# Writing the low part of a weight chunk over its raw words, and giving the slot back when TensorE has used the chunk

### What does this kernel compute?

```
h    = layer_norm(concat(meta, x))
proj = h @ w_in + b_in                         # 1024 x 7168: Q, K, V, conv GLU, gates
o    = diff_attention(q, k, v)                 # 8 heads, two softmax maps each, block-causal
y    = (sig(gA) * (o @ w_attn_proj) + sig(gC) * conv_module(c)) @ w_out + b_out
h    = layer_norm(alpha * h + y)
q    = h @ peer_wq                             # 8 heads x 256
s    = q . subkeys ; top 16 of 128 twice, then top 16 of 256 -> experts e, gate
act  = gelu(h @ peer_u[e]) ; f = (gate * act) @ peer_v[e]
out  = layer_norm(alpha * h + f)
```

### Which lines change?

The low part no longer has slots of its own. VectorE writes `raw - high` over the raw words, and the slots that held low parts become further slots for transfers. A slot is now given back when TensorE has used the chunk, whether it was split or not, so SyncE waits on `used` alone and no longer on `lo_made`. There are 10 spots up to chunk 63, 14 from 64 to 95, 9 in `peer_u` and 11 in `peer_v`; the high slots stay as they were (6, then 5). A chunk takes the spot whose last chunk is the oldest. `LENT` gives the spots that lie over other data a pretended last chunk, so that they come into use later: 18 to 21 at chunk 67, and 16 and 17 at chunk 233. The wait for `at_o` moves with them from chunk 64 to chunk 67.

```diff
-RAWS = [(0, 1, 2, 3), (18, 19, 20, 21, 0, 1, 2, 3), (0, 1, 2, 3), (0, 1, 2, 3, 16, 17)]
+SPOTS = [(0, 1, 2, 3, 10, 11, 12, 13, 14, 15), (0, 1, 2, 3, 10, 11, 12, 13, 14, 15, 18, 19, 20, 21),
+         (0, 1, 2, 3, 10, 11, 12, 13, 14), (0, 1, 2, 3, 10, 11, 12, 13, 14, 16, 17)]
 HIGHS = [(4, 5, 6, 7, 8, 9)] * 2 + [(4, 5, 6, 7, 8)] * 2
-LOWS = [(10, 11, 12, 13, 14, 15)] * 2 + [(10, 11, 12, 13, 14)] * 2
+LENT = {16: C_V - 1, 17: C_V - 1, 18: C_FILL + 16, 19: C_FILL + 16, 20: C_FILL + 16, 21: C_FILL + 16}
...
-            r, h, l = raws[(i - RUNS[use]) % len(raws)], his[split % len(his)], los[split % len(los)]
-            self.raw.append(r), self.hi.append(h), self.lo.append(l)
+            r = min(SPOTS[use], key=lambda x: last.get(x, -1))
+            h = min(HIGHS[use], key=lambda x: last.get(x, -1))
+            self.raw.append(r), self.hi.append(h), self.lo.append(r)
...
+            in_values = min(i for i in range(CHUNKS) if ring.raw[i] >= 18)
             for i in range(CHUNKS):
-                if i == C_ATTN:
+                if i == in_values:
                     sp.wait_ge(at_o, HEADS)
                 if ring.raw_before[i] is not None:
-                    before, was_raw = ring.raw_before[i]
-                    sp.wait_ge(lo_made if was_raw else used, ring.made[before] if was_raw else before + 1)
+                    sp.wait_ge(used, ring.raw_before[i] + 1)
                 sp.dma_start(raw(i), chunk_source(i)).then_inc(raw_in[ring.raw[i]], 16)
```

More of the change, by code:

```diff
@@ L90, in __init__ @@
         self.raw_before, self.parts_before = [], []
-        last, loads = {}, {}
+        last, loads = dict(LENT), {}
         for i in range(CHUNKS):
             use = len([x for x in RUNS if x <= i]) - 1
-            raws, his, los = RAWS[use], HIGHS[use], LOWS[use]
-            first = RUNS[use] if use != 1 else 0
-            split = i - first - len([x for x in WHOLE if first <= x < i])
-            r, h, l = raws[(i - RUNS[use]) % len(raws)], his[split % len(his)], los[split % len(los)]
-            self.raw.append(r), self.hi.append(h), self.lo.append(l)
+            r = min(SPOTS[use], key=lambda x: last.get(x, -1))
+            h = min(HIGHS[use], key=lambda x: last.get(x, -1))
+            self.raw.append(r), self.hi.append(h), self.lo.append(r)
             self.made.append(len([x for x in range(i + 1) if x not in WHOLE]))
-            self.raw_before.append(last.get(r, (C_V - 1, False) if r in (16, 17) else None))
+            self.raw_before.append(last.get(r))
             self.parts_before.append(last.get(h))
-            last[r] = (i, i not in WHOLE)
+            last[r] = i
             if i not in WHOLE:
-                last[h], last[l] = (i, False), (i, False)
+                last[h] = i
             loads[r] = loads.get(r, 0) + 1
@@ L854, in high @@
                     if ring.parts_before[i] is not None:
-                        act.wait_ge(used, ring.parts_before[i][0] + 1)
+                        act.wait_ge(used, ring.parts_before[i] + 1)
                     nc.scalar.activation(hi(i), raw(i), ACT.Copy).then_inc(hi_made, 1)
```

### Where does the old version spend its time?

The page is one execution under the profiler, slowest core; times in us unless marked ns, Lnnn a source line. Parts: engine busy times, 40 slices in busy tenths (PEclk is TensorE's granted clock), DMA queues, the critical chain, the costliest instruction groups (busy, mean ns, idle before and its releaser), DMA issues.

```text
span 942.3 us, 11144 instructions; the slowest of 8 cores (923.0 to 942.3 us)
## 1 busy us (share of the span) xinstructions
PE 846.4 (90%) x3951; PEld 651.4 (69%) x3951; DVE 704.7 (75%) x1139; ACT 574.8 (61%) x934; POOL 20.3 (2%) x41
## 2 busy tenths in 40 slices
PE   3799998989999959887999889998989899999996
PEld 2687876887877748655863367776767687777775
DVE  5786206775887457876789678887887799999997
ACT  3763215544778567554841178787877677777774
POOL 1030000000000030000000000000000000000000
PEclk9999999999999989998999999999999999999998
DMA  8830202347001074589779888887888999999995
GB/s 253 259 96 10 86 0 88 115 146 211 2 26 64 1 244 136 162 285 325 255 227 277 263 267 277 256 262 255 265 256 258 322 333 326 335 325 325 337 331 193
DMA packets 55063, 199.16 MB, mean 211 GB/s; under 512 B 6386, under 2 KB 6546, under 8 KB 54880
## 3 DMA queue, kind: packets, MB, share of 16 engines
q1 hardware_dynamic: 51984, 188.31, 62.4%
q0 software_dynamic: 3024, 10.14, 3.8%
HBM read 197.89 MB, written 0.52 MB: 211 GB/s over the span
## 4 chain that ended last, share of the span: by engine, by line
PE 35%; DMA 28%; DVE 16%; issue 13%; ACT 6%; POOL 1%; SPq 0%; DVEq 0%; POOLq 0%
DMA raw<-in_v 13%; DMA raw<-in_u 11%; DVE part L1180 10%; PE ps L474 8%; PE ps L476 8%; PE ps L475 8%; ACT part L856 4%; PE ps L495 4%; PE ps L542 2%; DMA raw<-in_weights 2%; ACT hot L1119 1%; DMA sub<-in_subkeys 1%; PE ps L591 1%; DMA identity<-in_identity 1%; PE ps L524 1%
## 5 line engine op out<-in xcount | busy, mean ns | idle before, releaser
L1180 DVE TENSOR_TENSOR part<-raw,part 128x1024 fp32r<-128x1024 f32 x314 | 377.7, 1221 | 104.2 <-ACT part L856 101.8
L856 ACT ACTIVATE part<-raw 128x1024 fp32r<-128x1024 f32 x314 | 327.1, 1055 | 156.0 <-DMA raw<-in_weights 63.0
L474 PE MATMUL ps<-part,hT 128*128 128x512 f32 (+1 forms) x352 | 144.5, 411 | 6.4 <-DVE part L1180 5.0
L476 PE MATMUL ps<-part,hT 128*128 128x512 f32 (+1 forms) x352 | 141.0, 400 | 0.0
L475 PE MATMUL ps<-part,hT 128*128 128x512 f32 (+1 forms) x352 | 140.9, 400 | 0.0
L474 PE MATMUL ps<-part,c_hi 128*128 128x512 f32 x256 | 104.4, 408 | 10.7 <-DVE c_lo L1609 7.8
L475 PE MATMUL ps<-part,c_hi 128*128 128x512 f32 x256 | 100.8, 394 | 0.0
L476 PE MATMUL ps<-part,c_lo 128*128 128x512 f32 x256 | 100.5, 393 | 0.0
L474 PE MATMUL ps<-part,h1T_hi 128*128 128x512 f32 x228 | 95.0, 417 | 4.7 <-DVE part L1180 3.6
L476 PE MATMUL ps<-part,h1T_lo 128*128 128x512 f32 x228 | 90.9, 399 | 0.0
L475 PE MATMUL ps<-part,h1T_hi 128*128 128x512 f32 x228 | 90.8, 398 | 0.0
(11 more groups left out here) (248 smaller groups left out, 1097.5 us busy)
## 6 DMA issues: line engine op xcount, KB each, us to landing
raw<-in_u SPq DMA_DIRECT2D x128, 512.0 KB, 5.1
raw<-in_v SPq DMA_DIRECT2D x128, 512.0 KB, 6.9
raw<-in_weights SPq DMA_DIRECT2D x96, 512.0 KB, 5.7
xin<-in_x POOLq DMA_DIRECT2D x6, 512.0 KB, 5.0
xin<-in_x SPq DMA_DIRECT2D x2, 512.0 KB, 7.7
qk_bias<-in_qk_bias POOLq DMA_DIRECT2D x2, 512.0 KB, 9.6
tg<-in_gate_bias POOLq DMA_DIRECT2D x4, 256.0 KB, 4.2
sub<-in_subkeys POOLq DMA_DIRECT2D x1, 1024.0 KB, 10.3
```

Source lines behind the costliest of these rows:

```text
L474: nc.tensor.matmul(dst, w_hi, x_hi, start=first, stop=False)
L476: return nc.tensor.matmul(dst, w_lo, x_hi, start=False, stop=last)
L856: nc.scalar.activation(hi(i), raw(i), ACT.Copy).then_inc(hi_made, 1)
L1180: nc.vector.tensor_tensor(lo(i), raw(i), hi(i).bitcast(F32), ALU.subtract).then_inc(lo_made, 1)
```

### What were the times without the change?

| | us |
|---|---|
| median of 3 runs (lowest, highest) | 942.18 (934.24, 972.07) |
| the profiled execution | 944.08 |
| its span, core 6, the slowest | 942.3 |
| spans of the other cores | 923.0 to 939.3 |
| TensorE busy, core 6 | 846.4 (90%) |
| VectorE busy | 704.7 (75%) |
| ScalarE busy | 574.8 (61%) |
| moved from HBM | 197.89 MB, 211 GB/s over the span |

### What was expected?

The loop of transfer, high part, low part and next transfer was taken to bound peer_u, full DMA peer_v. Gains of 24+8+13.5+1.5+2+2+3.5 = 54.5 us, taken off 944.1 or 942.2, gave 889 us, range 872 to 920.

### Faster or slower?

The kernel now needs 5.3% less time.

| | before | after |
|---|---|---|
| median of 10 runs each, us | 941.82 (934.24 to 972.07) | 890.46 (888.75 to 893.73) |
| ratio after / before, 95% interval | | 0.947 (0.945 to 0.949) |
| span of the slowest core, profiled | 942.3 (core 6) | 889.4 (core 2) |
| span of core 6 | 942.3 | 885.6 |

The kernel is 5.3% faster; 889 was forecast. In some executions of either kernel a few cores are granted a lower clock and the time is some per cent longer; the ratio leaves out those where this is over about 1.5%.

A forecast was written before the change was run, and what follows sets the result against it.

The forecast's parts named there:

- The loop of raw slots bounds U: peer_u, chunks 132 to 223: four raw slots, each awaiting an earlier low part, hold chunks to 1.82 us at least, 2.02 observed.
- Writing in place costs nothing: VectorE's low split written over its input: stays at 1.22 us, cost 0, other bound 31 us.
- The new loop doesn't bind: peer_u with transfers waiting for chunk i-9: one turn 10.6 us for nine chunks, 1.18 us each, so not limiting.
- U takes 162 us: peer_u, chunks 132 to 223: 162 us instead of 186, floor 155; gain 24 us (0 to 31).
- V wins 8 us through a lead of five chunks: peer_v, chunks 224 to 351: transfers issued through 234 instead of 229 at its start, five chunks x 1.59 = 8 us.
- The second attention half wins 13.5: Second attention half: chunks 46 and 47 sent ahead of the biases, 11 us, plus 2.5 us for the clock (0 to 16.4).
- The start wins 1.5: Kernel start: chunks 6 to 9 issued at once shorten TensorE's 3.22 us wait for VectorE; gain 1.5 us (0 to 3.2).
- The smaller places: Short gains outside the main stages: start 1.5, end of GLU 2, `w_attn_proj` 2, whole chunks 3.5 us.
- A: Rival, both expert stages: queues and five high slots couple the engines; peer_u gains 8, peer_v 0; 914 us, chance 0.15.
- B: Rival, both expert stages: TensorE binds all of it, peer_u at 155 and peer_v at 192 us; 874 us, chance 0.12.
- C: Rival, whole kernel: look-ahead hardly grows and earlier transfers only queue, so time stays at 942 us; chance 0.07.
- D: Rival, GpSimd queue: frames and sub-keys wait behind SyncE's queued chunks, 8 x 9.5 = 76 us, slower kernel; chance 0.03.

### Why was the prediction right, and where its steps missed?

The range, the direction and the size held: 890.5 against 889. The steps, in its order:

*The loop of raw slots bounds U.* Right, and shown: with that wait back U has 187.5 us, and without it 155, in the changed kernel and in each of the four with old waits elsewhere.

*Writing in place costs nothing.* Right: 1218 ns against 1221, and no time is left over with the old waits put back.

*The new loop doesn't bind.* Right in its outcome. The term was mis-sized: a turn was put at 10.6 us for nine chunks from durations alone, with 6.9 us for the landing. The runs with five and six spots show 11.2 and 12.0 us with a landing of only 4.8 and 5.2, since a chunk also waits 2.5 to 2.9 us in line for the three engines. At 12 us nine spots still give 1.33 us a chunk, under 1.69.

*U takes 162 us.* Mis-sized: it takes 155.0 (155.6 from the first split matmul), the floor that the prediction had worked out (92 x 1.40 + 32 x 0.81). I had added 7 us for coupling between four resources that are all nearly full, and there was none. The prediction also gave DMA a free share of 0.17 in U and expected 0.90 or more: it is 0.98.

*V wins 8 us through a lead of five chunks.* This step failed. It took the transfers that are sent when TensorE begins chunk 224 for the lead, and what shortens V is how early its first dozen transfers have landed. Counted from that moment, as medians of each core's own value (so V is up to 0.6 us from the figures above):

| | sent by then | landed by then | chunk 235 lands, us | V, us |
|---|---|---|---|---|
| before | 6.5 | 2 | 15.9 | 206.3 |
| after | 8 | 4 | 12.1 | 202.6 |
| old waits in peer_v only | 4 | 3 | 17.4 | 207.6 |
| six spots in peer_u | 9 | 2 | 15.3 | 205.2 |

The prediction had 11 sent after; on core 2 it is 8, and three more follow within 1.2 us. V follows the landing of chunk 235 and neither of the two counts: with six spots most are sent, and V is still 2.6 us longer than after. From that landing to V's end it is 190.0 to 191.0 us in every kernel with whole transfers in V but one. The exception is the one with four high slots, with 195.1. Timeline of ScalarE's splits around that moment, before (chunk 224 begins at 727.03; the splits are of chunks 227, 228 and 229):

```profile
730.90 1.06 ACT L856 ACTIVATE part<-raw 128x1024 fp32r<-128x1024 f32 x1 [1.80 <-DMA raw<-in_v]
...
733.80 1.06 ACT L856 ACTIVATE part<-raw 128x1024 fp32r<-128x1024 f32 x1 [1.36 <-DMA raw<-in_v]
735.23 1.06 ACT L856 ACTIVATE part<-raw 128x1024 fp32r<-128x1024 f32 x1 [0.37 <-DMA raw<-in_v]
```

and after (chunk 224 begins at 678.98; chunks 229 and 230):

```profile
678.98 0.39 PE L470 MATMUL ps<-part,c_hi 128*128 128x512 f32 x1
```
```profile
681.55 1.06 ACT L852 ACTIVATE part<-raw 128x1024 fp32r<-128x1024 f32 x1 [0.40 <-DMA raw<-in_v]
683.61 1.06 ACT L852 ACTIVATE part<-raw 128x1024 fp32r<-128x1024 f32 x1 [1.00 <-DMA raw<-in_v]
```

Chunk 229 is there 8.2 us after the beginning before (core 6), and 2.6 us after it now (core 2): 5.6 us or 3.5 chunks, near the 4.2 and 5.2 us that the stage and its experiment show. From there on ScalarE waits for DMA again.

*The second attention half wins 13.5.* Right in place and mechanism, shown by the run with eight late transfers; 10.8 us on core 6. The terms were 11 for the two waits, of which 1.9 stay as a wait of L629, so 9.1, and 2.5 for the clock, for which 1.7 are left; it came back from 0.91 to 1.00 on this core. Of the eight cores after, five have a clock of 1.00 between 330 and 378 us and take 48.2 us for this stage; three have 0.96 and take 49.5.

*The start wins 1.5.* Failed. On core 6 chunks 4 to 9 are sent 9 to 20 us earlier but land only 1 to 4 us earlier, since the first 25 us are full of transfers. Its windows before and after:

```profile
0.00:25.00 25.00, 9.03 (x27) 6.71 (x28) 14.56 (x21) 9.07 (x14) 3.02 (x9) 1.00 0.85 255
```
```profile
0.00:25.00 25.00, 8.55 (x25) 6.32 (x26) 14.56 (x21) 9.46 (x16) 3.02 (x9) 1.00 0.90 290
```

With a DMA share of 0.85 already, an earlier issue mostly queues longer. And TensorE's wait of 3.22 us in the earlier trace rows was read wrongly: it doesn't stand behind these chunks. VectorE and TensorE of core 6 after:

```profile
30.94 1.22 DVE L1176 TENSOR_TENSOR part<-raw,part 128x1024 fp32r<-128x1024 f32 x1 [1.25 <-ACT part L852]
...
36.33 1.28 DVE L1212 TENSOR_TENSOR hT<-ps,hT 128x512 fp32r<-128x512 f32 x2
...
37.76 1.94 PE L520 MATMUL ps<-identity,xn 128*128 128x128 f32 x8 [3.22 <-DVE hT L1212]
```

From that low part on VectorE works without a gap until TensorE goes on, and so it does before, from 30.95 us on. The wait is VectorE's own work, and is there to the same digit. From its first work to the first turn of softmax weights TensorE takes 144.2 us before and 145.0 after, as medians over the cores.

*The smaller places.* `oT_late` 2.0 as predicted, the GLU's end 4.3 for 2, the whole chunks 5.0 for 3.5 by the prediction's border.

*The rivals.* A (five high slots couple the stages) fell with U at its floor, though one slot fewer shows that it was only one slot away. B had U right (155) and V wrong. C (no change) fell with the result. D, the GpSimd queue, did not come: the frames take 4.0 us from issue to landing, 5.0 before, and the sub-keys about the same (10.3 us before). The four rows of gate biases take 7.7 us for 4.2, and TensorE doesn't wait for them.

```profile
xin<-in_x POOLq DMA_DIRECT2D x6, 512.0 KB, 4.0
...
sub<-in_subkeys POOLq DMA_DIRECT2D x1, 1024.0 KB, 10.5
```

That the total came out so close is luck, as the misses cancel. On core 6, by the prediction's border, it is 6 us more in U, 1.5 more in the whole chunks, 2 more at the GLU's end, 4 less in V, 3 less in the attention half and 1.5 less at the start. And the slowest core is another one now, 3.8 us behind core 6.

### What carries over to other kernels?

Where the chain alternates between a transfer, the work on it and the next transfer, and no engine is full, look at the number of slots and at who gives them back. With enough of them this stage took what the next engine's floor said, worked out from the spacing of its matmuls. Size the ring from a measured turn and not from a sum of durations, since standing in line added about a third here (12 us for 9), and give a hand-ordered engine at least as many slots as its order runs ahead. In the stage that DMA fills, more spots changed only its beginning: what counted there was how early the first transfers landed, and not how many had been sent. Before calling a small rest unexplained, look at each core's granted clock.

### What did the runs show of the hardware?

A DMA share of 0.98 didn't mean that DMA was the limit. In U after, the share is 0.98 at 306 GB/s, yet TensorE never waits, and with half the bytes the stage takes the same 155.0 us; in V the share is 1.00 at 328 GB/s and half the bytes make the stage 14 us shorter. Between 700 and 860 us all eight cores of the changed kernel move 328 to 330 GB/s; pieces of 20 us on core 2 range from 309 to 347. The Trainium skill, HBM Reference (section Specifications), puts a core's share at about 358 GB/s when both cores of a pair read. The 328 to 330 measured here are 8% below that.

More transfers in flight at a full DMA only wait longer. In peer_v the median from issue to landing went from 6.9 us to 11.6 at the same rate:

```profile
raw<-in_v SPq DMA_DIRECT2D x91, 512.0 KB, 11.6
```

11.6 us at 1.59 us a chunk are 7.3 transfers in flight, against 4.3 before, both estimates.
